# Modulation and low-rank gate products as full-width matmuls, and no round trip of the modulation through DRAM

## The edit

The modulation sums are computed with a full 128 x 128 block of ones, so that the two gates come out broadcast on all partitions, and the shift and scale by sixteen one-column matmuls that give them as columns. ScalarE copies the gates and VectorE reads the columns from PSUM; the DRAM buffer `mod_rows` and its five transfers are gone. The low-rank gate product is done in two halves of 512 tokens instead of four column tiles of 256, one half ahead of the transposes and one behind; `alrT` holds one row of 1024 tokens per rank instead of four stacked quarters, and `aup` is loaded once (two small transfers instead of eight). The log-decay product then runs without row tiles. The router's shift product moves from the cumulative sums to the front of attention. Hunks with only names of semaphores and counts are left out.

```diff
@@ -215,7 +214,7 @@
         sel, sel_g, mask_g, sel_id = R2[:, 6160:6192], R2[:, 6192:6196], R2[:, 6196:6200], R2[:, 6200:6201]
 
         small_w = sb("small_w", [P, 384])
-        aup = small_w[:, 0:256]
+        aup = small_w[0:RANK + 1, 0:256]
         wlr = small_w[:, 256:384].rearrange("p (k n) -> p k n", k=KT)
         logits = small_w[:, 0:NT * NR].rearrange("p (t n) -> p t n", t=NT)
 
@@ -272,10 +271,8 @@
         attnT = [WK[:, 1024 * i:1024 * (i + 1)] for i in range(2)]
         oaT = R4[:, 0:4096].rearrange("p (h t) -> p h t", h=NH)
         obT = R4[:, 4096:8192].rearrange("p (h t) -> p h t", h=NH)
-        alrT = WK[:, 2048:2304]
-        wr_shift = WK[:, 2304:2304 + KT * NR].rearrange("p (k n) -> p k n", k=KT)
-        mod_sum = R4[:, 5120:6144].rearrange("p (g n) -> p g n", g=2)
-        scale2 = bcols[:, 0:KT]
+        alrT = WK[0:RANK + 1, 2048:3072]
+        wr_shift = WK[:, 3072:3072 + KT * NR].rearrange("p (k n) -> p k n", k=KT)
         gv_tmp = R2[:, 4096:8192].rearrange("p (t n) -> p t n", t=NT)
         oa2 = [R2[:, 1024 + 512 * i:1536 + 512 * i] for i in range(2)]
         o_att = R2[:, 0:4096].rearrange("p (h t d) -> p h t d", h=NH, t=NT)
@@ -357,7 +354,7 @@
                     e.wait_ge(s["ada_done"], g * KT + j - 3 + (1 if dynamic else 0))
                 e.dma_start(aw[j % 4], ada_v[:, j, ds(g * 2048, 2048)]).then_inc(ada_ld[j % 4], 16)
 
-            e.dma_start(cact[:, 0, :], io["c"].rearrange("(p j) -> p j", j=KT)).then_inc(s["mods_ld"], 16)
+            e.dma_start(cact[:, 0, :], io["c"].rearrange("(p j) -> p j", j=KT)).then_inc(s["c_ld"], 16)
             def load_x(t0, n, ld):
                 e.dma_start(x_all[:, t0:t0 + n, :],
                             x_v[t0:t0 + n].rearrange("t p n -> p t n")).then_inc(ld, 16)
@@ -390,9 +387,8 @@
             small(wr[:, :, 0:NG], io["router_group_w"].rearrange("(p k) n -> p k n", p=P))
             small(wr[:, :, NG:NR], io["router_expert_w"].rearrange("(p k) n -> p k n", p=P))
             small(A2[:, :], io["norm2_g"].rearrange("(p k) -> p k", p=P))
-            for q in range(4):
-                small(aup[32 * q:32 * q + RANK, :], io["gla_alpha_up"])
-                small(aup[32 * q + RANK:32 * q + RANK + 1, :], vec("gla_alpha_b"))
+            small(aup[0:RANK, :], io["gla_alpha_up"])
+            small(aup[RANK:RANK + 1, :], vec("gla_alpha_b"))
             small(wlr, w_in_v[:, :, O_GLR:O_GLR + RANK])
             assert n_small == {"early_ld": N_EARLY, "small_ld": N_SMALL}
             e.wait_ge(s["in_ld8"], 16)
@@ -408,15 +404,8 @@
 
             load_section(2, O_DV)
             load_section(3, O_GQK)
-            e.wait_ge(s["mods_row"], 1)
-            e.dma_start(mod_rows.rearrange("(g q n) -> q g n", g=2, q=4), mod_sum[0:P:32]).then_inc(s["mods_ld"], 16)
-            e.wait_ge(s["mods_ld"], 32)
-            e.dma_start(S2[:, :], mod_rows[D:2 * D].rearrange("(p k) -> p k", p=P)).then_inc(s["mods_ld"], 16)
-            e.dma_start(scale2, mod_rows[2 * D:3 * D].rearrange("(p k) -> p k", p=P)).then_inc(s["mods_ld"], 16)
-            for x in range(2):
-                e.dma_start(gate[:, x, :], mod_rows[3 * D * x:3 * D * x + D].partition_broadcast(P)).then_inc(s["mods_ld"], 16)
             e.wait_ge(s["small_ld"], 16 * N_SMALL)
-            e.wait_ge(s["mods_col"], 1)
+            e.wait_ge(s["mods_col"], 2)
             e.dma_start(wr_rows.rearrange("(p k) n -> p k n", p=P), wr[:, :, :]).then_inc(s["small_ld"], 16)
             e.wait_ge(s["small_ld"], 16 * (N_SMALL + 1))
             e.dma_start(wr[:, :, :], wr_rows.rearrange("(k p) n -> p k n", p=P),
@@ -582,7 +571,7 @@
 
 
             e.wait_ge(s["qk_sum"], 2 + NT)
-            e.memset(alrT, 1.0).then_inc(s["alr_ones"], 1)
+            e.memset(WK[0:32, 2048:3072], 1.0).then_inc(s["alr_ones"], 1)
             e.wait_ge(s["qT_done"], NT)
             e.wait_ge(s["kT_done"], NT)
 
@@ -774,15 +763,26 @@
 
 
             e.wait_ge(s["ada_done"], 3 * KT + 1)
-            for g in range(2):
-                for q in range(4):
-                    last = mm(bank(6 + g)[32 * q:32 * q + 32, :], onesf[:, 0:32], acc[:, 1 + g, 512 * q:512 * q + 512])
+            for b, (g, o) in enumerate(((1, 0), (1, 512), (2, 1024), (2, 1536))):
+                mm(bank(4 + b), onesf[:, :], acc[:, g, o:o + 512])
+            e.wait_ge(s["proj_free"], NT + NT + 1)
+            for j in range(KT):
+                mm(bank(0)[:, j:j + 1], acc[:, 1, 1024 + j:2048:KT], onesf[:, 0:1])
+            for j in range(KT):
+                last = mm(bank(0)[:, 8 + j:9 + j], acc[:, 2, j:1024:KT], onesf[:, 0:1])
             last.then_inc(s["mods_ps"], 1)
 
+            def glr(half):
+                for k in range(KT):
+                    last = mm(bank(1 + 2 * half)[0:RANK, :], wlr[:, k, :], hT[:, k, half * 512:(half + 1) * 512],
+                              k == 0, k == KT - 1)
+                last.then_inc(s["glr_mm"], 1)
+
+            e.wait_ge(s["proj_free"], 4 + 2 * NT)
+            glr(0)
+            e.wait_ge(s["gates_done"], 1)
             for t in range(NT):
                 e.wait_ge(s["rope_done"], t + 1)
-                if t == 1:
-                    e.wait_ge(s["mods_row"], 1)
                 if t >= 2:
                     e.wait_ge(s["qT_done"], t - 1)
                     e.wait_ge(s["kT_done"], t - 1)
@@ -790,11 +790,8 @@
                     last = nc.tensor.transpose(bank(4 + 2 * (t % 2) + h // NH)[:, (h % NH) * P:(h % NH + 1) * P],
                                                U[:, h // NH, t, (h % NH) * P:(h % NH + 1) * P], ident[:, :])
                 last.then_inc(s["qk_tr"], 1)
-            for k in range(KT):
-                for q in range(4):
-                    last = mm(bank(1)[32 * q:32 * q + RANK, 0:256], wlr[:, k, :], hT[:, k, 256 * q:256 * q + 256],
-                              k == 0, k == KT - 1)
-            last.then_inc(s["glr_mm"], 1)
+            glr(1)
+            e.wait_ge(s["mods_col"], 1)
 
 
 
@@ -844,6 +841,8 @@
                     last.then_inc(s["att_o"], 1)
 
                 scores(0)
+                if values_in is not None:
+                    e.wait_ge(s["mods_col"], 3)
                 section_tile(n, 0, 0, KT // 2)
                 scores(1)
                 section_tile(n, 0, KT // 2, KT)
@@ -861,17 +860,19 @@
                     section_tile(n, NT - 1, KT - tail, KT)
                 weigh(NT - 1)
 
-            e.wait_ge(s["glr_done"], 1)
+            e.wait_ge(s["glr_done"], 2)
             e.wait_ge(s["kT_done"], NT)
+            e.wait_ge(s["mods_col"], 2)
+            for k in range(KT):
+                last = mm(bank(7)[:, 0:NR], onesf[:, :], wr_shift[:, k, :], k == 0, k == KT - 1)
+            last.then_inc(s["mods_ps"], 1)
 
             attend(0, 2, 4 + 2 * NT + 1)
             with e.Fori(1, NH) as h:
                 attend(h, h + 2)
 
-            for u in range(2):
-                for q in range(4):
-                    r = slice(32 * q, 32 * q + RANK + 1)
-                    last = mm(bank(q)[:, u * 256:(u + 1) * 256], alrT[r, u * P:(u + 1) * P], aup[r, :])
+            for t in range(NT):
+                last = mm(bank(0, 4)[:, t * 256:(t + 1) * 256], alrT[:, t * P:(t + 1) * P], aup)
             last.then_inc(s["z_step"], 1)
 
 
@@ -903,9 +904,6 @@
                 last = mm(bank(b), tri[:, :], sp[:, 512 * b:512 * (b + 1)])
                 if b == 0:
                     e.wait_ge(s["early_sig"], 1)
-                    e.wait_ge(s["mods_col"], 1)
-                    for k in range(KT):
-                        mm(bank(6)[:, 64:64 + NR], onesf[:, :], wr_shift[:, k, :], k == 0, k == KT - 1)
                 for x in range(4 * b, 4 * b + 4):
                     chunk = mm(bank(6)[:, 2 * x:2 * x + 2], sp[:, x * P:(x + 1) * P], blk[:, 0:P:CH])
             last.then_inc(s["cum_mm"], 1)
@@ -915,7 +913,6 @@
             sums_to_end(3)
             turn_ob(5)
             e.wait_ge(s["dec_done"], 1)
-            e.wait_ge(s["mods_col"], 2)
             sums_to_end(2).then_inc(s["cum_mm"], 1)
             turn_ob(6)
             turn_ob(7)
@@ -1309,7 +1306,7 @@
                            (s["gla_o_done"], 1), (s["h2_eva"], 1), (s["m_eva"], 1), (s["m_hhT"], 1), (s["scores_ready"], 1),
                            (s["m2_mm"], 1)):
                 e.sem_inc(sem, n)
-            e.wait_ge(s["mods_ld"], 16)
+            e.wait_ge(s["c_ld"], 16)
             act(cact[:, 1, :], cact[:, 0, :], ACT.Exp, scale=-1.0).then_inc(s["cact_1"], 1)
 
 
@@ -1381,7 +1378,16 @@
                 act(ssqk[:, 16 * t:16 * t + 16], ssqk[:, 16 * t:16 * t + 16], ACT.Sqrt, scale=1.0 / DK,
                     bias=EPS).then_inc(s["sd_ready"], 1)
             e.wait_ge(s["mods_ps"], 1)
-            act(mod_sum, bank(6, 2).rearrange("p (g n) -> p g n", g=2), ACT.Copy).then_inc(s["mods_row"], 1)
+            for b in range(4):
+                last = act(gate[:, b // 2, (b % 2) * 512:(b % 2 + 1) * 512], bank(4 + b), ACT.Copy)
```

(38 more changed lines are left out.)

## What the kernel has to compute

```python
c_act = jax.nn.silu(c)
mod = (c_act @ ada_w[l] + ada_b[l]).reshape(B, N_MOD, D)
shift1, scale1, gate1, shift2, scale2, gate2 = [mod[:, i, None, :] for i in range(N_MOD)]
h = rms_norm(x, norm1_g[l]) * (1.0 + scale1) + shift1
u = h @ w_in[l]
(g_q, g_k, g_v, g_r, g_lr, d_q, d_k, d_v, gate_a, gate_b) = jnp.split(u, split_idx, axis=-1)
...
    log_a = jax.nn.log_sigmoid((a_lr @ alpha_up + alpha_b).astype(jnp.float32)) / GLA_GATE_TAU
...
x = x + gate1 * (merged @ w_out[l])
h2 = rms_norm(x, norm2_g[l]) * (1.0 + scale2) + shift2
y = hier_moe(h2, router_group_w[l], router_group_b[l], router_expert_w[l], ...)
x = x + gate2 * y
```

## Where the time went without the edit

| | before |
|---|---|
| median of 3 runs | 1547.3 us (1545.95 to 1549.71) |
| profiled execution, its own time / span | 1547.3 / 1545.5 us |
| PE busy | 1487.5 us (96%) |
| DVE busy | 523.1 us (34%) |
| ACT busy | 342.2 us (22%) |
| DMA | 292.36 MB, mean 189 GB/s |
| mean granted TensorE clock | 0.989 |

### One profiled run, no edit

The page is one execution under the profiler, slowest core; times in us unless marked ns, Lnnn a source line. Parts: engine busy times, 40 slices in busy tenths (PEclk is TensorE's granted clock), DMA queues, the critical chain, the costliest instruction groups (busy, mean ns, idle before and its releaser), DMA issues.

```text
span 1545.5 us, 20573 instructions
## 1 busy us (share of the span) xinstructions
PE 1487.5 (96%) x8083; PEld 670.5 (43%) x8083; DVE 523.1 (34%) x1096; ACT 342.2 (22%) x668; POOL 104.8 (7%) x139
## 2 busy tenths in 40 slices
PE   4999899999999999999999999999998899999996
PEld 3544455555545555444444455543332233333332
DVE  6786432323234134622222355662111111111111
ACT  3512422323235424211111112211111111111110
POOL 1000000000000000000000001001111101112111
PEclk9999999999999899999999999999999999999999
DMA  9860201010101011011130752489999999999994
GB/s 377 299 261 18 74 0 55 0 55 0 41 0 41 1 28 28 28 41 41 41 122 0 290 213 95 160 326 334 410 408 412 410 387 376 405 407 408 404 413 159
DMA packets 74624, 292.36 MB, mean 189 GB/s; under 512 B 13136, under 2 KB 37934, under 8 KB 54577
## 3 DMA queue, kind: packets, MB, share of 16 engines
q1 hardware_dynamic: 67986, 274.51, 45.1%
q0 software_dynamic: 6560, 16.77, 4.3%
HBM read 277.47 MB, written 20.09 MB: 193 GB/s over the span
## 4 chain that ended last, share of the span: by engine, by line
PE 77%; DMA 6%; SPq 2%; ACT 1%; DVE 1%; issue 1%; POOL 0%; POOLq 0%; ACTq 0%; DVEq 0%
PE PS L716 73%; DMA R<-in_expert_w 4%; DMA HT<-in_expert_w 2%; SPq L468 1%; PE PS L1184 1%; SPq L473 1%; PE PS L832 1%; ACT R L1305 1%; PE PS L1218 1%; PE PS L1087 0%; DVE R L1623 0%; PE PS L945 0%; PE PS L894 0%; ACT L1305 0%; DVE R L1615 0%
## 5 line engine op out<-in xcount | busy, mean ns | idle before, releaser
L716 PE MATMUL PS<-R 128*32 128x512 f32 (+5 forms) x3934 | 756.1, 575 | 14.5 <-DMA R<-in_expert_w 10.3
L716 PEld LDWEIGHTS PS<-R 128*32 128x32 f32 (+3 forms) x3934 | 260.6, 129 | 391.8 <-issue 377.4
L716 PE MATMUL PS<-R,HT 128*128 128x512 f32 (+1 forms) x768 | 340.4, 597 | 0.7 <-ACT R L1305 0.7
L716 PE MATMUL PS<-HT,R 128*32 128x512 f32 (+2 forms) x1200 | 296.4, 593 | 3.2 <-DMA WK<-in_expert_w 2.6
L1615 DVE TENSOR_TENSOR R<-R,PS 128x512 f32<-128x512 f32 (+1 forms) x95 | 71.5, 770 | 451.3 <-PE PS L716 451.3
L716 PEld LDWEIGHTS PS<-R,HT 128*128 128x128 f32 x768 | 143.2, 191 | 165.7 <-issue 163.8
L1305 ACT ACTIVATE R<-PS 128x512 f32<-128x512 f32 (+4 forms) x131 | 78.6, 609 | 405.2 <-PE PS L716 267.7
L716 PEld LDWEIGHTS PS<-HT,R 128*32 128x32 f32 (+1 forms) x1200 | 101.4, 131 | 134.6 <-issue 133.6
L716 PE MATMUL PS<-WK,R 128*32 128x512 f32 (+1 forms) x496 | 106.2, 593 | 2.5 <-DMA HT<-in_expert_w 2.5
L680 POOL DMA_INDIRECT out_rows<-R x36 | 52.3, 1454 | 294.6 <-DVE R L1623 152.4
L1623 DVE SCALAR_TENSOR_TENSOR R<-PS,R,gate 128x1024 f32<-128x1024 f32 (+1 forms) x23 | 28.5, 1237 | 129.1 <-PE PS L716 123.7
(11 more groups left out here) (246 smaller groups left out, 829.0 us busy)
## 6 DMA issues: line engine op xcount, KB each, us to landing
R<-in_expert_w SPq DMA_DIRECT2D x42, 2048.0 KB, 27.4
R<-in_expert_w SPq DMA_DIRECT2D x48, 1024.0 KB, 19.6
R<-in_ada_w SPq DMA_DIRECT2D x24, 1024.0 KB, 7.8
HT<-in_expert_w SPq DMA_DIRECT2D x11, 2048.0 KB, 22.6
HT<-in_expert_w SPq DMA_DIRECT2D x18, 1024.0 KB, 11.0
WK<-in_expert_w SPq DMA_DIRECT2D x7, 2048.0 KB
R<-in_w_in SPq DMA_DIRECT2D x6, 2048.0 KB
R<-in_w_in SPq DMA_DIRECT2D x16, 512.0 KB, 4.6
```

The costliest lines, as they stand in the source:

```text
L716: return nc.tensor.matmul(o, l, r, start=a, stop=z)
```

## On the chip

Slower: a run takes 0.83% more time than it did.

The changed kernel took 1563.32 us (median of 4 runs, 1559.93 to 1565.43) beside 1548.51 us for the kernel before: ratio 1.0083, 95% interval 1.0064 to 1.0101, which is 12.9 us slower (9.9 to 15.6). Run again beside the kernel before on another occasion, it gave 1.0103 (1.0082 to 1.0124). The profiled execution after has a span of 1555.6 us, against 1545.5 us. It was faster than the four timed ones of the changed kernel, whose spans are 1558.1 to 1563.7 us; its mean granted clock is 0.992, that of the profiled execution before 0.989.

The account below looks back on a forecast made before the run. TensorE was taken to bound the stretch before attention: scores 11.6 us later plus a net 0.7 us in the later log-decay stage, about +12 us, all reaching the end; 1559 us, range 1555 to 1563.

Parts of the forecast that it names:

- unpacked price: Between key projection and attention: a full 512-column pass costs 0.44 us, and each float32 product has two.
- four broadcast sums: Modulation sums after the key projection: four broadcast products at 8 x 0.44 us, 3.5 us in all.
- one-column products: Modulation shift and scale before attention: sixteen products, 32 records at 0.11 us each, 3.5 us.
- first half: Low-rank gate product ahead of the q/k transposes: 16 x 0.44 us, 7.0 us, ending at 165.0 us.
- transposes: The q/k transposes between the halves of the low-rank product: about 1.05 us a tile, 8.4 us.
- handover: Eviction and handover after the second half of the low-rank product, before attention: about 0.8 us.
- router product: Router bias product moved ahead of the scores: 1.9 us, as before; its leaving the later stage counted as -1.7 us.
- log-decay product: Later stage, after attention: from 1.1 us packed to about 16 x 0.22 = 3.5 us, +2.4 us.
- 11.6 us of the forecast: Start of the first attention scores: near 183.1 us instead of 171.54 us, 11.6 us later.
- removed transfers of the modulation through DRAM: Stretch before attention: the removed transfers had ended no TensorE wait; no gain was counted.
- new order: TensorE sequence from key projection to scores: sums, first low-rank half, transposes, second half, handover, router bias product.
- rival that the delay only moves work ahead of expert loading with slack: Whole kernel: the 11.6 us delay is absorbed and the end stays near 1548 us; same 0.06.

## Afterwards

### Why the prediction was right in its total, and where its steps missed

The prediction said 1559 us, 12 us slower than the 1547.3 us that it started from, since packed TensorE products become unpacked ones on the path. The kernel became 12.9 us slower in one comparison and 15.9 us in the other. The ratio of the first, 1.0083, gives 1560.1 us from 1547.3, inside the range of 1555 to 1563 us; the median itself, 1563.3 us beside 1548.5 us for the kernel before, lies just above it.

**The main cause** is more work on TensorE in a stretch where TensorE sets the time: between the key projection and attention. Two sets of products that were packed into tiles of the array stand there unpacked, and the stretch grew from 20.60 to 37.60 us. In it the modulation sums grew from 1.85 to 10.90 us (3.43 us for the four broadcast products and 7.47 us for the sixteen one-column products), and the low-rank product from 5.30 us with its handover to ScalarE to 9.16 + 7.04 + 0.72 us. The transposes had taken 13.45 us, 4.0 us of it waiting and part of the rest at a clock of 0.63 (159 to 163 us); behind the first half of the low-rank product they took 7.90 us. The router product, moved there, took 1.88 us.

Both sets have a share at the end. With the low-rank products put back into tiles, so that the new modulation sums remained with the router product in its new place, the kernel was 6.6 us slower than before (ratio 1.0043, 1.0027 to 1.0060); with the low-rank part and the moved router product alone, 6.0 us (1.0039, 1.0025 to 1.0053). Which share is larger these intervals do not settle. Moving the router product alone changed nothing (0.9997).

**The unpacked price was right.** The prediction priced a product of 512 columns at two passes of 0.44 us, which gave 7.0 us for a half of the low-rank product and 3.5 us for the four broadcast sums; measured 7.04 us for the second half, at a clock of 1.00, and 3.43 us. The old product of 3.65 us held 64 records of 256 columns. With each half cut into two column tiles at its place, the second half fell from 7.04 to 3.63 us. The Trainium skill, "TensorE: Matmul & The Clock Gate", section "Why this matters for your kernels", says that small products whose outputs start at partitions 32j use different column groups of the array and run side by side; these traces agree, with 7.04 against 3.63 us.

**The one-column products were mis-sized: 3.5 us forecast, 7.47 us measured.** This is the largest wrong term. The prediction took their rate, 0.11 us a record, from earlier one-column sums at 29.5 us, whose stationary operand is 128 consecutive columns. The new ones take every eighth column. With sixteen products on consecutive columns added in front of them in one kernel, a weight load took 192 ns on consecutive columns against 335 ns on every eighth, and a record came every 0.12 against 0.24 us. The Trainium skill, "Advanced Engine Details and Errata", section "SBUF Cachelines", says that reads which touch a new 16-byte line each time lose speed; a stride of eight float32 values is 32 bytes, and the trace agrees with 335 against 192 ns.

**The first half was priced at full clock: 7.0 us forecast, 9.16 us measured.** These are its rows in the changed kernel, with the one-column products before it. The columns are the stretch and its length in us, busy time and count of PE, PEld (weight loads), DVE, ACT and POOL, then the granted clock, the DMA share and GB/s:

```profile
154.50:158.00 3.50, 3.50 (x17) 3.49 (x15) 2.90 (x8) 0.09 (x1) 0.84 (x1) 1.00 1.06 408
158.00:162.00 4.00, 4.00 (x18) 3.98 (x19) 0.40 (x2) 0.00 (x0) 0.00 (x0) 0.70 0.10 35
162.00:166.00 4.00, 4.00 (x6) 0.69 (x6) 1.15 (x4) 2.06 (x4) 0.00 (x0) 0.50 0.10 37
166.00:171.10 5.10, 5.10 (x12) 1.02 (x10) 0.00 (x0) 0.00 (x0) 0.00 (x0) 0.96 0.20 32
```

From 154.50 us TensorE does only one-column products, busy throughout by the record. The clock falls to 0.70 in the second row and is 0.50, the lower level of 1.2 GHz, while the first half starts; 6 records fit into 4 us there, 12 into the next 5.1 us. In the kernel with the low-rank part alone, without these products, the same half ran at 1.00 and took 6.96 us. The kernel before showed the same sequence elsewhere, behind the one-column sums from which the prediction took its rate, which start between 29.5 and 32.9 us:

```profile
28.00:32.00 4.00, 3.71 (x31) 3.52 (x31) 2.66 (x4) 0.00 (x0) 0.00 (x0) 1.00 1.06 394
32.00:36.00 4.00, 4.00 (x21) 3.00 (x21) 2.04 (x7) 2.38 (x4) 0.00 (x0) 0.72 1.02 406
```

So the lowered clock could have been priced from the profile before. That the one-column products are its cause rests on this repetition: no run left out only them, as the kernel with the low-rank part alone kept the packed sums as a whole. The Trainium skill, "TensorE: Matmul & The Clock Gate", section "What's actually happening", says that a monitor of TensorE's activity switches its clock between 1.2 and 2.4 GHz; the rows at 0.50 and at 1.00 agree with two levels.

**The smaller terms held**: transposes 7.90 us (8.4 forecast), handover 0.72 (0.8), router product 1.88 (1.9), log-decay product 3.65 (3.5). The removed transfers of the modulation through DRAM ended no wait on TensorE in this stretch, as forecast: its three waits, 1.53, 2.49 and 1.65 us, ended on ScalarE and VectorE. The prediction called these waits short; they were 5.7 of the 20.60 us. Its new order had no wait but one handover, and that came true. The rival that the delay only moves work ahead of expert loading with slack, so that the end stays near 1548 us, fell.

**The sum was right partly by luck.** The first scores start 17.00 us later, not the 11.6 us of the forecast. All of it, with 2.6 us for the log-decay product less 1.7 us for the router product that left the later stage, would be 18 us instead of the forecast 12. The profiled spans differ by 10.1 us only, since in that pair the changed kernel had full clock in the stretch behind attention and the other one 0.86 (4.52 us), and took 2.50 us less in the rest.

Executions with like clocks show what the change costs at the end. Of all executions listed with their clocks in the comparisons, those at a mean granted clock of 0.991 or 0.992 have medians of 1542.8 us (7 of the kernel before) and 1559.0 us (9 of the changed one), those at 0.986 to 0.988 1547.6 us (8) and 1563.6 us (9): 16 us in both groups, which mix several sets of runs. So most of the 18 us reach the end, as the prediction said of its 12; attention behind the stretch took 316.83 us, as before (316.84). The start of the forecast helped its total too: 1547.3 us is above the median of the 31 such executions of the kernel before, 1545.8 us. The last 2 us stay open, since a step of 0.001 in the mean clock goes with more than 1 us (1541.28 us at 0.993, 1549.20 us at 0.987).

### What to carry to other kernels

Matmuls with few output rows or few contraction rows, cut into four tiles of the array, cost here between a quarter and a third of their unpacked form (3.65 us against 14.0 us at full clock for the low-rank product, 1.08 against 3.65 us for the log-decay). Before writing such a product out whole, look whether TensorE sets the time in that stretch, and price it by passes of full width. Look also at which waits the new work can fill. A saved round trip through memory bought nothing visible here, where no transfer ended a wait of TensorE. Price a weight load by a row with the same stride, and look in the profile at the granted clock behind the products whose rate you borrow.

### What the runs showed of the hardware

A stationary operand of 128 x 128 float32 read with a stride of 32 bytes took 335 ns to load, against 192 ns with consecutive columns at a granted clock of 1.00. At 0.50 the strided loads took 335 ns too. Weight loads filled 7.45 of the 7.47 us of the strided one-column products.

A stretch in which TensorE was busy by its records with one-column products ended with the clock falling to 0.50, and the full-width products behind it took 9.16 us instead of 6.96 us.

The whole time of one and the same kernel moved with the granted clock: the kernel before took 1541.28 us at a mean of 0.993 and 1549.20 us at 0.987, in one set of runs. Two single executions can differ by that much without any cause in the code.
